# Prompt attention of a hybrid encoder step: the mask of the diagonal block, by a one-row product on TensorE instead of split copies on VectorE

## The chip, the core and the metric

The kernel runs on one core of a Trainium2 chip. A core has five engines that run side by side and meet at semaphores: PE (TensorE, matrix products, with PEld for its weight loads), DVE (VectorE), ACT (ScalarE), POOL (GpSimd) and SP (which issues DMAs here). PE writes its products to PSUM, eight banks of 128 partitions by 512 fp32 numbers; DVE and ACT read them from there. The metric is the time of one execution on the device in microseconds (us), smaller is better.

## The reference

One inference step of one layer. A prompt of 2048 frames (1024 wide) and 32 sample frames pass a token mixer, half retention and half differential attention, and then a squared-ReLU MLP. What matters here is the differential attention of the prompt: 4 heads, each with two maps of 64 features, with a mask that is causal by chunks of 64 frames.

```python
CHUNK = 64
Q_BLOCK = 128

def diff_attention_core(q, k, v, mask, lam, subln_w, lambda_init):
    s = jnp.einsum('bqhd,bkhd->bhqk', q, k).astype(jnp.float32) * (DIFF_DK ** -0.5)
    s = jnp.where(mask[None, None], s, NEG_INF)
    p = jax.nn.softmax(s, axis=-1).reshape(B, DIFF_HEADS, 2, Lq, Lk)
    a = p[:, :, 0] - lam * p[:, :, 1]
    o = jnp.einsum('bhqk,bkhv->bqhv', a.astype(v.dtype), v)
    ...
        mask = kpos[None, :] < (qpos[:, None] // CHUNK + 1) * CHUNK
```

A block of 128 queries sees all keys up to its own 128. In its own (diagonal) block of keys the first 64 queries must not see the last 64 keys; nothing else is masked.

## The kernel before

The program has four phases with a barrier of all engines between them: retention, the projection for the attention (`diff_projection_phase`), the mixer (`mix_phase`: prompt attention, output projection, then the sample frames' attention), and the MLP (`ffn_phase`). All are written out by hand: each engine has its own list of instructions, with semaphore waits in between, and runs it in order. The change touches `mix_phase` alone, and in it the prompt's part.

There the work is split into 64 items: query block t from 0 to 15, head h from 0 to 3, item n = 4t + h. An item's keys are `width(t)` = 128(t+1) columns, cut by `chunks(t)` into pieces of up to 512 for each of the two maps, map 0 and map 1 in turn; the last piece of each map holds the diagonal block. Blocks 0 to 3 have one chunk per map, 4 to 7 two, 8 to 11 three, 12 to 15 four. Per item:

- PE, `scores` (line 1319): a chunk's scores go to one of four banks `SP_` in turn; the bank must have been copied out (semaphore `s_sc`, four chunks back). Map 0 lies on rows 0 to 63 of the array, map 1 on rows 64 to 127.
- DVE, `copies` (lines 1186 to 1192): each chunk goes to `S` in SBUF, with its row maximum. A chunk without the diagonal takes one instruction (line 1186). The last of each map takes three: a memset of the hidden 64x64 corner with -1e30 (line 1189), a copy of the first 64 queries without those columns (1190), and one of the last 64 queries at full width (1192).
- DVE `negmax` (1200), ACT `exps` (1100), then DVE `combine` (1208 to 1215), which weighs the two maps against each other.
- PE, `weigh`: transposes of the combined rows in groups of four key blocks (1335), copied to `AT` by ACT (1123), and the products with V (1349). DVE scales the result (1250).

An item is computed one ahead. In the loop of item n PE first runs the scores of item n+1 up to `ahead` (2, 3, 5 or 6 chunks for one, two, three or four per map), then a quarter of an earlier block's output projection (`pe_quarter`, line 1285; at head 3 before the scores), at head 2 the transposes of the next block's keys and queries (1298), and then `weigh(n)`, in which the remaining chunks of item n+1 stand between transposes and products, one after each group. At head 0 the transposes for the output projection (1269) follow. DVE copies the first half of item n+1's chunks, combines item n, and copies the second half.

Of the kernel before, what the change touches and what calls it, by code (L numbers as in the profile page):

```python
# [9 lines left out]
BF16 = mybir.dt.bfloat16  # L10
ALU = mybir.AluOpType
# [3 lines left out]
P = 128  # L15
CHUNK = 64
# [7 lines left out]
NEG = -1e30  # L24
# [606 lines left out]
def mix_phase(nc, banks, seq, past, dec, x_p, x_s, q_scratch, ret_scratch, k_p, v_p, k_s, v_s,  # L631
# [9 lines left out]
    with phase(nc) as ctx:  # L641
        def sb(name, shape, dt=F32):
            return ctx.enter_context(nc.sbuf_tensor(f"mix_{name}", shape, dt))

        def sem(name):
            return nc.alloc_semaphore(f"mix_{name}")

        SP_, T, O, Y = banks[0:4], banks[4:6], banks[6], banks[7]
        wt = Weights(nc, ctx, "mixw", 2, 8, staged=False)
        KT = sb("KT", [P, 4, seq])  # L650
# [5 lines left out]
        assert nt >= 10  # L656
        wt.raw = [V[:, nt - 8 + 4 * i:nt - 4 + 4 * i, :] for i in range(2)]
        AT = sb("AT", [P, nt, P])
        kn = [sb(f"kn{u}", [P, N]) for u in range(2)]
        qn = sb("qn", [P, N])  # L660
        qTs = [sb(f"qT{u}", [P, 4, P]) for u in range(2)]
# [28 lines left out]
        s_qk = sem("scores_psum")  # L690
        s_sc = sem("scores_sbuf")
# [9 lines left out]
        s_mTp, s_mTh, s_mTl = sem("mixT_psum"), sem("mixT_hi"), sem("mixT_lo")  # L701
        s_yp, s_y = sem("y_psum"), sem("y_sbuf")
        s_sy, s_my, s_ry, s_yn = sem("y_sumsq"), sem("y_meansq"), sem("y_rstd"), sem("y_normed")
        s_lam2 = sem("lambda_second_sum")

        wv = w_out.rearrange("(k p) n -> k p n", p=P)
        kv = k_p.rearrange("(n p) h d -> n p (h d)", p=P)
# [8 lines left out]
        def width(t):  # L716
            return (t + 1) * P
# [31 lines left out]
        def bank_of(use):  # L749
            return T[t_uses[use] % 2]  # L750
# [81 lines left out]
        def d_gpsimd(pool):  # L832
            if D > nt:
                pool.wait_ge(d_av, D - nt)
            nc.gpsimd.memset(AT[:, (D - 1) % nt, :], 0.0).then_inc(d_zero, 1)
            pool.wait_ge(d_mo, 1)
# [154 lines left out]
        with nc.Block() as block:  # L991
# [51 lines left out]
            @block.gpsimd  # L1043
            def _(pool):
                nc.gpsimd.memset(half[:], -0.5).then_inc(s_lamc, 1)
                pool.wait_ge(s_lamc, 1)

                def rstd_o(n):
                    pool.wait_ge(s_mo, n + 1)
                    nc.gpsimd.tensor_tensor(out=ro[n % 2][:], in0=mos[n % 2][:], in1=half[:], op=ALU.pow).then_inc(s_ro, 1)  # L1050

                for n, (t, h) in enumerate(items):
                    rstd_o(n)
                    if h == 0 and t >= 2:
                        rstd_y(pool, t - 2)
                    if h == 1 and t >= 2:
                        residual(pool, t - 2)
                for t in (nt - 2, nt - 1):
                    rstd_y(pool, t)
                    residual(pool, t)  # L1060
                d_gpsimd(pool)
# [93 lines left out]
            def _(dve):  # L1155
# [20 lines left out]
                def copies(n, blocks, first):  # L1176

                    for i, (m, c, w) in enumerate(blocks):
                        t, h = items[n]  # L1180
                        j = qk_first[n] + first + i
                        dve.wait_ge(s_qk, j + 1)
                        src, dst = SP_[j % 4], S[n % 2][m]
                        acc = mx[n % 2][:, m, c // N:c // N + 1]
                        if c + w < width(t):
                            last = nc.vector.tensor_scalar(dst[:, c:c + w], src[:, 0:w], 1.0, None, ALU.mult,  # L1186
                                                           ALU.max, accum_out=acc)
                        else:
                            nc.vector.memset(dst[0:CHUNK, c + w - CHUNK:c + w], NEG)
                            nc.vector.tensor_scalar(dst[0:CHUNK, c:c + w - CHUNK], src[0:CHUNK, 0:w - CHUNK], 1.0,  # L1190
                                                    None, ALU.mult, ALU.max, accum_out=acc[0:CHUNK])
                            last = nc.vector.tensor_scalar(dst[CHUNK:P, c:c + w], src[CHUNK:P, 0:w], 1.0,
                                                           None, ALU.mult, ALU.max, accum_out=acc[CHUNK:P])
                        last.then_inc(s_sc, 1)

                def negmax(n):
                    t, h = items[n]
# [92 lines left out]
            @block.tensor  # L1290
            def _(pe):
                pe.wait_ge(s_ident, 16)

                def transposes(use, src, sem_in, count):
                    wait_free(pe, use)
                    pe.wait_ge(sem_in, count)
                    for k in range(4):
                        last = nc.tensor.transpose(bank_of(use)[:, k * P:(k + 1) * P], src[:, k * P:(k + 1) * P],
                                                   ident[:])
                    last.then_inc(s_ktr, 1)  # L1300

                def kq(t):
                    transposes(("k", t), kn[t % 2], s_kq[t % 2], 16 * (t // 2 + 1))
                    transposes(("q", t), qn, s_q, 16 * (t + 1))

                def scores(n, first, end):

                    if n >= ntot:
                        return
                    t, h = items[n]  # L1310
                    if h == 0 and first == 0:
                        for use in (("k", t), ("q", t)):
                            pe.wait_ge(freed(use), t_uses[use] // 2 + 1)
                    for i, (m, c, w) in list(enumerate(chunks(t)))[first:end]:
                        j = qk_first[n] + i
                        if j >= 4:
                            pe.wait_ge(s_sc, j - 3)
                        rows = slice(m * DK, (m + 1) * DK)
                        nc.tensor.matmul(SP_[j % 4][:, 0:w], qTs[t % 2][rows, h, :], KT[rows, h, c:c + w],  # L1319
                                         start=True, stop=True).then_inc(s_qk, 1)  # L1320

                def weigh(n, ahead):

                    t, h = items[n]
                    gs = groups(t)
                    if h == 0:
                        pe.wait_ge(s_vl[t], 16)

                    def tr(g):  # L1330
                        use = ("A", n, g)
                        wait_free(pe, use)
                        pe.wait_ge(s_A, at_before[n] + g + 1)
                        for i, kb in enumerate(gs[g]):
                            last = nc.tensor.transpose(bank_of(use)[:, i * P:(i + 1) * P],
                                                       S[n % 2][0][:, kb * P:(kb + 1) * P], ident[:])
                        last.then_inc(s_ATp, 1)

                    tr(0)
                    for g in range(len(gs)):  # L1340
                        if g + 1 < len(gs):
                            tr(g + 1)
                        scores(n + 1, ahead + g, ahead + g + 1)
                        if n >= 2 and g == 0:
                            pe.wait_ge(s_osc, n - 1)
                        use = ("A", n, g)
                        pe.wait_ge(freed(use), t_uses[use] // 2 + 1)
                        for kb in gs[g]:
                            last = nc.tensor.matmul(O[:, (n % 2) * HD:(n % 2 + 1) * HD], AT[:, kb, :],  # L1349
                                                    V[:, kb, h * HD:(h + 1) * HD],  # L1350
                                                    start=(kb == 0), stop=(kb == t))
                    last.then_inc(s_o, 1)
                    scores(n + 1, ahead + len(gs), None)

                kq(0)
                scores(0, 0, None)
                for n, (t, h) in enumerate(items):
                    half = len(chunks(items[n + 1][0])) // 2 if n + 1 < ntot else 0
                    ahead = half + (half + 1) // 2
                    if h < 3:  # L1360
                        scores(n + 1, 0, ahead)
                    if h and t:
                        pe_quarter(pe, t - 1, h - 1)
                    if h == 0 and t >= 2:
                        pe_quarter(pe, t - 2, 3)
                    if h == 3:
                        scores(n + 1, 0, ahead)
                    if h == 2 and t + 1 < nt:
                        kq(t + 1)
                    weigh(n, ahead)  # L1370
                    if h == 0 and t:
                        pe_mix(pe, t - 1, 4 * t)
                pe_quarter(pe, nt - 2, 3)
                pe_mix(pe, nt - 1, ntot)
                for q in range(4):
                    pe_quarter(pe, nt - 1, q)
                d_tensor(pe)
# [528 lines left out]
```

## Time and profile before

| | |
|---|---|
| median of three runs | 3355.14 us |
| lowest, highest | 3348.65, 3356.8 us |
| span of the profiled execution | 3353.9 us |
| DVE copies of diagonal blocks (lines 1189 to 1192) in that execution | 147 us busy in 128 blocks |
| prompt attention in that execution | about 854 to 1611 us |

The page doesn't give the profiled execution's own time apart from its span, from the first to the last instruction; what lies around it is judged by the median, 1.2 us above the span. In the tables of the trace, busy time is the time in which an engine ran an instruction; idle time before an instruction is put down to what ended it ("issue" is time in which it waited for nothing that the profile shows). A record of PE's first product after its weights had to be loaded in the open begins at that load. A product of fp32 numbers stands as two records, one for each pass over its columns, so that 320 score chunks are 640 records. A row with "64*128" used 64 rows and 128 columns of the array.

### The profile page before, as it was taken

The page shows a single profiled execution, that of the slowest core. Times are in us where ns is not written, and L with a number is a line of the kernel's source. Part 1 is how long each engine was busy: PE and PEld are TensorE (multiplying, and loading weights), DVE is VectorE, ACT ScalarE, POOL GpSimd, SP SyncE. Part 2 cuts the span into 40 slices and gives each one's busy share as a digit, 9 for nine tenths or more (in the row PEclk, how much of TensorE's full clock was granted, in tenths as well). Part 3 has the DMA queues.
Part 4 walks back from the last instruction along what each step waited for, and adds up shares of the span by engine and source line. Part 5 has one row for each costly group of instructions (what it writes and reads, how often), then busy time and mean ns, then how long its engine had stood idle before and what let it go on. Part 6 is the DMA issues. An engine that isn't in the chain of part 4 may idle for free. (4 is left out here: it accounts for less than half of the span.)

```text
span 3353.9 us, 39557 instructions
## 1 busy us (share of the span) xinstructions
PE 3019.8 (90%) x14974; PEld 2454.3 (73%) x14974; DVE 1545.8 (46%) x3107; ACT 933.4 (28%) x1862; POOL 300.2 (9%) x309
## 2 busy tenths in 40 slices
PE   5999995999578899989767999999986999999997
PEld 4888884888356666666536888888866999889995
DVE  3322223322466666666214444444446444544446
ACT  3222222111344444444323111112223121112212
POOL 0211111111011111000000000000004000000002
PEclk8999997999698998999867999999998999999998
DMA  4110103221311111100433111111123111111112
GB/s 145 32 32 32 32 12 135 75 81 66 112 54 51 51 48 34 43 29 23 154 107 101 51 51 50 38 50 50 50 69 121 51 50 38 50 38 50 38 63 91
DMA packets 106175, 205.01 MB, mean 61 GB/s; under 512 B 11104, under 2 KB 48224, under 8 KB 106080
## 3 DMA queue, kind: packets, MB, share of 16 engines
q1 hardware_dynamic: 103776, 195.35, 17.6%
q0 software_dynamic: 2304, 8.39, 0.7%
q8 instruction: 60, 0.98, 0.1%
q14 instruction: 35, 0.29, 0.0%
HBM read 168.71 MB, written 35.00 MB: 61 GB/s over the span
## 5 line engine op out<-in xcount | busy, mean ns | idle before, releaser
L1791 PE MATMUL bank<-ffn_hTh,ffn_uph 128*128 128x352 f32 (+1 forms) x1280 | 453.7, 354 | 22.8 <-DVE ffn_upl L1677 14.2
L1728 DVE TENSOR_TENSOR ffn_facc<-bank,ffn_facc 128x512 f32<-128x512 f32 x510 | 345.1, 689 | 233.8 <-PE bank L1807 233.3
L1791 PE MATMUL bank<-ffn_hTl,ffn_uph 128*128 128x352 f32 (+1 forms) x1280 | 452.6, 354 | 0.0
L1791 PE MATMUL bank<-ffn_hTh,ffn_upl 128*128 128x352 f32 (+1 forms) x1280 | 452.1, 353 | 0.0
L1807 PE MATMUL bank<-ffn_dnh,ffn_hidh 128*128 128x512 f32 x1088 | 427.5, 393 | 6.0 <-DVE ffn_dnl L1684 3.5
L1807 PE MATMUL bank<-ffn_dnh,ffn_hidl 128*128 128x512 f32 x1088 | 425.8, 391 | 0.0
L1807 PE MATMUL bank<-ffn_dnl,ffn_hidh 128*128 128x512 f32 x1088 | 425.7, 391 | 0.0
L1707 DVE SCALAR_TENSOR_TENSOR ffn_relu<-bank,ffn_relu 128x352 f32<-128x352 f32 (+1 forms) x160 | 94.6, 591 | 504.0 <-ACT ffn_relu L1628 504.0
L1791 PEld LDWEIGHTS bank<-ffn_hTh,ffn_uph 128*128 128x128 f32 x1280 | 243.6, 190 | 48.1 <-DVE ffn_upl L1677 14.5
L1791 PEld LDWEIGHTS bank<-ffn_hTl,ffn_uph 128*128 128x128 f32 x1280 | 243.5, 190 | 23.4
L1791 PEld LDWEIGHTS bank<-ffn_hTh,ffn_upl 128*128 128x128 f32 x1280 | 243.2, 190 | 22.6
L1807 PEld LDWEIGHTS bank<-ffn_dnh,ffn_hidh 128*128 128x128 f32 x1088 | 205.5, 189 | 50.2 <-DVE ffn_facc L1728 4.2
L176 PE MATMUL bank<-retw_whi,retp_hTh 128*128 128x512 f32 x544 | 217.7, 400 | 25.1 <-DVE ret_rope_b L386 15.0
L1628 ACT ACTIVATE ffn_relu<-bank 128x352 f32<-128x352 f32 (+1 forms) x160 | 82.8, 518 | 560.3 <-PE bank L1791 550.0
L1807 PEld LDWEIGHTS bank<-ffn_dnh,ffn_hidl 128*128 128x128 f32 x1088 | 205.3, 189 | 43.4
L1807 PEld LDWEIGHTS bank<-ffn_dnl,ffn_hidh 128*128 128x128 f32 x1088 | 205.5, 189 | 42.3
L1607 ACT ACTIVATE ffn_dnh<-ffn_raw 128x1024 fp32r<-128x1024 f32 x64 | 64.5, 1052 | 605.2 <-PE bank L1807 590.5
L1319 PE MATMUL bank<-mix_KT,mix_qT 64*128 64x512 f32 (+3 forms) x640 | 210.9, 605 | 20.7 <-DVE mix_S L1186 19.4
L176 PE MATMUL bank<-retw_whi,retp_hTl 128*128 128x512 f32 x544 | 214.4, 394 | 0.0
L176 PE MATMUL bank<-retw_wlo,retp_hTh 128*128 128x512 f32 x544 | 214.3, 394 | 0.0
L1349 PEld LDWEIGHTS bank<-mix_V,mix_AT 128*128 128x128 f32 x1088 | 144.3, 209 | 64.8 <-issue 62.1
L1349 PE MATMUL bank<-mix_V,mix_AT 128*128 128x128 f32 x1088 | 162.5, 301 | 28.0 <-ACT mix_AT L1123 27.9
(213 smaller groups left out, 4633.5 us busy)
## 6 DMA issues: line engine op xcount, KB each, us to landing
ffn_raw<-in_w_up_dram SPq DMA_DIRECT2D x64, 512.0 KB, 4.2
ffn_raw<-in_w_down_dram SPq DMA_DIRECT2D x64, 512.0 KB, 4.2
ffnp_x<-x_scratch SPq DMA_DIRECT2D x24, 512.0 KB, 4.1
retp_x<-in_x_prompt_dram SPq DMA_DIRECT2D x16, 512.0 KB, 3.6
retw_raw<-in_w_in_dram SPq DMA_DIRECT2D x8, 1024.0 KB, 5.2
dpp_x<-in_x_prompt_dram SPq DMA_DIRECT2D x16, 512.0 KB, 3.7
mix_xr<-in_x_prompt_dram SPq DMA_DIRECT2D x16, 512.0 KB, 3.6
x_scratch<-mix_xr SPq DMA_DIRECT2D x16, 512.0 KB, 2.7
```

The costliest lines, as they stand in the source:

```text
L176: last = self.nc.tensor.matmul(out, l[:, k, :], r[:, c, k, :], start=(k == 0 and q == 0), stop=(k == kt - 1 and q == 2))
L1319: nc.tensor.matmul(SP_[j % 4][:, 0:w], qTs[t % 2][rows, h, :], KT[rows, h, c:c + w], start=True, stop=True).then_inc(s_qk, 1)
L1349: last = nc.tensor.matmul(O[:, (n % 2) * HD:(n % 2 + 1) * HD], AT[:, kb, :], V[:, kb, h * HD:(h + 1) * HD], start=(kb == 0), stop=(kb == t))
L1607: nc.scalar.activation(dnh[:, i, :], raw[i][:], ACT.Copy).then_inc(s_whi, 1)
L1628: nc.scalar.activation(rh[i % 2][:, 0:w], U[i % s.ru][:, 0:w], ACT.Relu).then_inc(s_r, 1)
L1707: nc.vector.scalar_tensor_tensor(out=rh[i % 2][:, 0:w], in0=U[i % s.ru][:, 0:w], scalar=0.0, in1=rh[i % 2][:, 0:w], op0=ALU.max, op1=ALU.m ...
L1728: nc.vector.tensor_tensor(out=part, in0=Dn[i % s.rd][:], in1=part, op=ALU.add).then_inc(s_add, 1)
L1791: last = nc.tensor.matmul(U[i % s.ru][:, 0:w], l[:, k, f * P:(f + 1) * P], r[:, k, c:c + w], start=(k == 0 and q == 0), stop=(k == 7 and q ...
L1807: last = nc.tensor.matmul(Dn[i % s.rd][:], l[:, f, tile * P:(tile + 1) * P], r[:, f, n * N:(n + 1) * N], start=(f == 0 and q == 0), stop=( ...
```

## The change

The mask becomes part of the product. Two constant rows of bf16 numbers are laid down once by POOL: `early`, with 1 for the first 64 queries and 0 for the last 64, and `hidden_keys`, with -1e30 for 64 keys. After the scores of a chunk with the diagonal block, PE adds the product of the two rows to the last 64 columns of the same bank, so that the hidden corner holds about -1e30; the semaphore for DVE moves to this second product. DVE then copies every chunk by the same one instruction, with the maximum over all 128 rows. PE waits once for the three memsets before the first scores.

```diff
+        early, hidden_keys = sb("early", [1, P], BF16), sb("hidden_keys", [1, CHUNK], BF16)
...
+                nc.gpsimd.memset(early[:, 0:CHUNK], 1.0).then_inc(s_mask, 1)
+                nc.gpsimd.memset(early[:, CHUNK:P], 0.0).then_inc(s_mask, 1)
+                nc.gpsimd.memset(hidden_keys[:], NEG).then_inc(s_mask, 1)
...
-                        if c + w < width(t):
-                            last = nc.vector.tensor_scalar(dst[:, c:c + w], src[:, 0:w], 1.0, None, ALU.mult,
-                                                           ALU.max, accum_out=acc)
-                        else:
-                            nc.vector.memset(dst[0:CHUNK, c + w - CHUNK:c + w], NEG)
-                            nc.vector.tensor_scalar(dst[0:CHUNK, c:c + w - CHUNK], src[0:CHUNK, 0:w - CHUNK], 1.0,
-                                                    None, ALU.mult, ALU.max, accum_out=acc[0:CHUNK])
-                            last = nc.vector.tensor_scalar(dst[CHUNK:P, c:c + w], src[CHUNK:P, 0:w], 1.0,
-                                                           None, ALU.mult, ALU.max, accum_out=acc[CHUNK:P])
-                        last.then_inc(s_sc, 1)
+                        nc.vector.tensor_scalar(dst[:, c:c + w], src[:, 0:w], 1.0, None, ALU.mult, ALU.max,
+                                                accum_out=acc).then_inc(s_sc, 1)
...
-                        nc.tensor.matmul(SP_[j % 4][:, 0:w], qTs[t % 2][rows, h, :], KT[rows, h, c:c + w],
-                                         start=True, stop=True).then_inc(s_qk, 1)
+                        if c + w < width(t):
+                            nc.tensor.matmul(SP_[j % 4][:, 0:w], qTs[t % 2][rows, h, :], KT[rows, h, c:c + w],
+                                             start=True, stop=True).then_inc(s_qk, 1)
+                        else:
+                            nc.tensor.matmul(SP_[j % 4][:, 0:w], qTs[t % 2][rows, h, :], KT[rows, h, c:c + w],
+                                             start=True, stop=False)
+                            nc.tensor.matmul(SP_[j % 4][:, w - CHUNK:w], early[:], hidden_keys[:],
+                                             start=False, stop=True).then_inc(s_qk, 1)
...
                 kq(0)
+                pe.wait_ge(s_mask, 3)
                 scores(0, 0, None)
```

PE in block 3, between two items, before: weighing, then the two score chunks of the next item (512 columns each, one per map), then a quarter of the output projection.

```order
L1335 MATMUL bank<-mix_ident,mix_S 128x128 x3
L1349 MATMUL bank<-mix_V,mix_AT 128x128 x3
L1319 MATMUL bank<-mix_KT,mix_qT 128x512 x2
L1285 MATMUL bank<-mixw_whi,mix_mTh 128x512
L1285 MATMUL bank<-mixw_wlo,mix_mTh 128x512
```

The same place after the change.

```order
L1337 MATMUL bank<-mix_ident,mix_S 128x128 x3
L1351 MATMUL bank<-mix_V,mix_AT 128x128 x3
L1319 MATMUL bank<-mix_KT,mix_qT 128x512
L1321 MATMUL bank<-mix_hidden_keys,mix_early 128x64
L1319 MATMUL bank<-mix_KT,mix_qT 128x512
L1321 MATMUL bank<-mix_hidden_keys,mix_early 128x64
L1281 MATMUL bank<-mixw_whi,mix_mTh 128x512
```

The two chunks, which were neighbours, now have a mask product between them and one behind.

PE inside the weighing of block 15, before: transposes of two groups, a score chunk of the next item with the diagonal block, products with V, and so on.

```order
L1335 MATMUL bank<-mix_ident,mix_S 128x128 x8
L1319 MATMUL bank<-mix_KT,mix_qT 128x512
L1349 MATMUL bank<-mix_V,mix_AT 128x128 x4
L1335 MATMUL bank<-mix_ident,mix_S 128x128 x4
L1319 MATMUL bank<-mix_KT,mix_qT 128x512
L1349 MATMUL bank<-mix_V,mix_AT 128x128 x4
L1335 MATMUL bank<-mix_ident,mix_S 128x128 x4
L1349 MATMUL bank<-mix_V,mix_AT 128x128 x8
```

The same place after the change.

```order
L1337 MATMUL bank<-mix_ident,mix_S 128x128 x8
L1319 MATMUL bank<-mix_KT,mix_qT 128x512
L1321 MATMUL bank<-mix_hidden_keys,mix_early 128x64
L1351 MATMUL bank<-mix_V,mix_AT 128x128 x4
L1337 MATMUL bank<-mix_ident,mix_S 128x128 x4
L1319 MATMUL bank<-mix_KT,mix_qT 128x512
L1321 MATMUL bank<-mix_hidden_keys,mix_early 128x64
L1351 MATMUL bank<-mix_V,mix_AT 128x128 x4
```

Here each of the two chunks stood alone among products of 128 rows, and is now followed by its mask product.

## Rows read from the trace of the kernel before

**Rows 1.** The page: the span and PE's busy time.
```profile
span 3353.9 us, 39557 instructions
PE 3019.8 (90%) x14974; PEld 2454.3 (73%) x14974; DVE 1545.8 (46%) x3107; ACT 933.4 (28%) x1862; POOL 300.2 (9%) x309
```
**Rows 2.** Busy time by stage: query blocks 0-3, 4-7, 8-11, 12-15.
```profile
core 0: us, PE busy (x) PEld busy (x) DVE busy (x) ACT busy (x) POOL busy (x), PEclk, DMA share, GB/s
850.00:990.00 140.00, 88.44 (x394) 61.11 (x394) 79.29 (x290) 58.01 (x165) 14.38 (x20) 0.77 0.27 95
990.00:1155.00 165.00, 146.36 (x699) 102.62 (x700) 106.29 (x352) 74.01 (x180) 20.35 (x24) 0.90 0.14 52
1155.00:1362.00 207.00, 187.52 (x956) 131.52 (x954) 135.92 (x432) 92.65 (x190) 19.99 (x24) 0.92 0.12 41
1362.00:1611.00 249.00, 226.12 (x1187) 154.46 (x1186) 161.92 (x487) 115.88 (x210) 20.66 (x24) 0.96 0.09 31
```
**Rows 3.** Waits, 854 to 1600 us: total us, times, longest.
```profile
DVE mix_S L1189 <- PE bank L1319: 81.1, 60, 3.7
DVE mix_osc L1250 <- PE bank L1349: 72.8, 53, 4.2
...
PEld bank L1319 <- DVE mix_S L1186: 53.1, 56, 3.8
...
PE bank L1335 <- DVE mix_S L1215: 44.4, 21, 10.2
...
PEld bank L1319 <- DVE mix_S L1192: 1.3, 7, 0.3
```
**Rows 4.** Groups by line, 850 to 1611 us: count, busy us, mean ns, idle before.
```profile
L1186 DVE TENSOR_SCALAR_CACHE_REDUCE mix_S<-bank 128x512 f32<-128x512 f32 x192 | 123.4, 686 | 60.2 <-PE bank L1319 60.2
...
L1192 DVE TENSOR_SCALAR_CACHE_REDUCE mix_S<-bank 64x128 f32<-64x128 f32 (+3 forms) x128 | 63.2, 494 | 1.7
L1190 DVE TENSOR_SCALAR_CACHE_REDUCE mix_S<-bank 64x64 f32<-64x64 f32 (+3 forms) x128 | 49.6, 388 | 0.9
...
L1189 DVE MEMSET mix_S<- 64x64 f32 x128 | 14.3, 112 | 81.8 <-PE bank L1319 81.1
...
L1190 DVE DVE_READ_ACCUMULATOR mix_S<-bank 64x1 f32 x128 | 9.5, 74 | 0.0
```
**Rows 5.** Timeline of PE in block 13, head 1: start us, us, what.
```profile
1450.65 0.60 PE L1335 MATMUL bank<-mix_ident,mix_S 128*128 128x128 f32 x4
1451.18 0.70 PE L1319 MATMUL bank<-mix_KT,mix_qT 64*128 64x256 f32 x2
1451.80 1.16 PE L1349 MATMUL bank<-mix_V,mix_AT 128*128 128x128 f32 x8
1452.80 0.38 PE L1335 MATMUL bank<-mix_ident,mix_S 128*128 128x128 f32 x2
1453.02 0.72 PE L1349 MATMUL bank<-mix_V,mix_AT 128*128 128x128 f32 x5
```
**Rows 6.** Timeline of PE in the sample's attention, products of 32 rows.
```profile
1678.85 1.09 PE L956 MATMUL bank<-mix_KT,mix_qT 64*32 64x512 f32 x16
1679.87 0.43 PE L928 MATMUL bank<-mix_ident,mix_kn 32*128 32x32 f32 x4
1680.23 1.38 PE L956 MATMUL bank<-mix_KT,mix_qT 64*32 64x512 f32 x32
```
**Rows 7.** Timeline of PE: two score chunks of block 3, one of block 15.
```profile
970.67 1.13 PE L1319 MATMUL bank<-mix_KT,mix_qT 64*128 64x512 f32 x4
971.73 0.50 PE L1285 MATMUL bank<-mixw_whi,mix_mTh 128*128 128x512 f32 x1
...
1558.54 1.12 PE L1319 MATMUL bank<-mix_KT,mix_qT 64*128 64x512 f32 x2
```
**Rows 8.** Timeline of PE: stalls in block 12 head 0, block 10 head 3, block 5 head 1.
```profile
1371.20 1.13 PE L1349 MATMUL bank<-mix_V,mix_AT 128*128 128x128 f32 x8 [1.39 <-ACT mix_AT L1123]
...
1297.96 1.90 PE L1335 MATMUL bank<-mix_ident,mix_S 128*128 128x128 f32 x8 [1.31 <-DVE mix_S L1215]
...
1040.43 0.47 PE L1285 MATMUL bank<-mixw_whi,mix_mTh 128*128 128x512 f32 x1 [1.03 <-DVE mix_mTl L1145]
```

More of the change, by code:

```diff
@@ L703, in mix_phase @@
         s_sy, s_my, s_ry, s_yn = sem("y_sumsq"), sem("y_meansq"), sem("y_rstd"), sem("y_normed")
-        s_lam2 = sem("lambda_second_sum")
+        s_mask, s_lam2 = sem("mask_rows_ready"), sem("lambda_second_sum")
         wv = w_out.rearrange("(k p) n -> k p n", p=P)
```

## The prediction

> **What bounds the kernel now.** I read the table by stage first, because a whole-span average says nothing about a change that touches one stage. The prompt's attention runs from about 854 to 1611 us; everything before and after it keeps its instructions. In that stage PE is busy 63, 89, 91 and 91% of the four stretches (query blocks 0-3, 4-7, 8-11, 12-15), DVE 57, 64, 66 and 65% [rows 2]. Over the span PE is busy 90% [rows 1]. So from block 4 on PE looks like the pacer, and a step is worth what it does to PE.
>
> Second, the waits of the stage, to see who waits for whom [rows 3]. DVE waits for PE before the copies of diagonal blocks (line 1189) 60 times, 81.1 us, and before scaling a head's output (line 1250) 53 times, 72.8 us; there are 64 heads. DVE is therefore early almost once per head, at two points, and both lie behind the diagonal copies or just ahead of them. PE does wait for DVE too: 53.1 us for score banks freed by whole-block copies (line 1186), 44.4 us for the combined rows (line 1215). But for banks freed by a diagonal copy (line 1192) it waits 1.3 us in all. The work that the change shortens is almost never the work that PE waits for.
>
> Third, PE's own sequence around a diagonal block [rows 5], since the change puts an instruction there. Two transposes follow each other into the next group in 0.22 us (1452.80 to 1453.02): 0.11 us each, with no gap between groups that use all 128 rows of the array. Four transposes from 1450.65 thus end at 1451.09, and eight weighing matmuls that end at 1452.80 began at 1451.92. The 0.83 us between hold one score chunk, which uses 64 rows. A lone pass of 256 columns is worth 0.22 us: from chunk to next group is 0.62 us for two passes of 256 [rows 5] and 1.06 us for two of 512 [rows 7], and half the difference is 0.22. 
>
> The Trainium skill states this as a rule, and against the change: "TensorEngine Tiling (Array Packing)", Key Properties, says that going from one tiling mode to another, not merely to another tile, drains the engine. The trace agrees with 0.195 us a change; a sum without that rule would put a mask at the streaming of 64 columns alone and the whole term below under 5 us.
>
> **The change part by part.** DVE loses a memset, a 64-row copy and its accumulator read per diagonal block: 14.3 + 49.6 + 9.5 = 73.4 us for 128 blocks; the second copy stays, on 128 rows instead of 64 [rows 4]. Width, not rows, sets a copy's time: 128x512 takes 686 ns, and the 64-row copies average 494 ns over four widths up to 512 [rows 4]. Per block that is 0.57 us. On the path I count it at nearly nothing: it lands in the two waits of DVE above, 153.9 us together [rows 3]. If that cover were gone it would be worth up to 73 us, which is the ceiling of any gain. Where it can count is at the fourth head of blocks 0 to 2, where PE waits for the combination and the first diagonal copy stands before it on DVE: 0.25 to 0.45 us less there after the mask's own delay, about 1 us in all.
>
> PE gains 128 masks. The price of one that stands alone: one more mode change, and a matmul of 64 columns. The nearest row for 32-row mode is in the decode stage [rows 6]: four transposes of 32 rows and the change back take 0.36 us (1679.87 to 1680.23). With a change at 0.195 each matmul is 0.04 us; with 0.06 us a matmul the change is 0.12 us. So a mask is 0.18 to 0.235 us; I take 0.20. Outer bounds are 0.11 (the change alone, at its cheapest here) and 0.30 (the same at the half clock, which holds part of the stage: granted 0.90 to 0.96 from block 4 on [rows 2]).
>
> "TensorE: Matmul & The Clock Gate", LDWEIGHTS, in the Trainium skill says a load goes by columns and not by rows, so one row would cost what 128 do, about 107 ns as its estimate; unhidden, that would make a mask 0.30 us and the sum below 3381 us. No row here shows a bf16 load.
>
> Which masks are exposed? Blocks 4 to 15 have 96. PE already stands still at three points of each query block, and a mask ahead of such a point is free [rows 8]: at head 0 the first weighing waits for ACT (1.39 us), at head 3 the first transposes wait for DVE's combination (1.31 us), at head 1 of blocks 4 to 7 the output projection waits for DVE (1.03 us). A head's loop computes the next head's scores. In the loops of blocks 4-7 both masks are within reach of a stall three times in four heads (the second mask at head 0, the first at 1 and 3): 5 of 8 exposed, 20 in four blocks. In those of 8-11 head 0's second and head 3's first are hidden: 6 exposed, 7 in block 11, whose last head already prepares block 12: 25. From block 12 on both diagonal chunks stand inside the weighing and only head 0's first is hidden: 7 exposed, 5 in block 15: 26. The two of block 4's first head, in block 3's loop, are hidden. Sum 71, hidden 25. 71 x 0.20 = **14.2 us**.
>
> Blocks 0 to 3 have one chunk per map, and the two maps use rows 0-63 and 64-127 of the array at once: two chunks of 512 columns take 1.13 us, a lone one 1.12 [rows 7]. A mask between them ends this overlap. A pair then costs two more passes and 0.4 us for two masks: 0.83 us at width 256, 1.05 at 384, 1.26 at 512. Heads that wait for DVE, ACT or a DMA (all of block 0's, and heads 1 and 3) hide it. Five don't: one at 256, two at 384, two at 512, 0.83 + 2.10 + 2.52 = 5.45 us. Less the 1 us above: **4.5 us**.
>
> Three small memsets on POOL and PE's wait for them come before the first scores, while PE still waits 10.2 us for the first combination (the longest wait of line 1335 [rows 3]): nothing. The rest of the program moves by what this stage moves. Sum: +18.7 us. The profiled span is 3353.9 us [rows 1], 1.2 us under the median of 3355.14, so the forecast is 3355 + 19 = **3374 us**.
>
> **Rivals.** *DVE was the late one after all* (faster). PE's stalls for DVE, once or twice in a query block, might each shrink by both copies: 28 stalls (heads 1 and 3 from block 4, four before) x 2 x 0.5 = 28 us, against 18.7. Shorter stalls would also lift the clock: 0.02 more of about 0.93 on some 560 us of streaming is 12 us. Time: 3355 + 19 - 28 - 12 = 3334. Against it: the copies that precede those stalls are whole blocks (line 1186), and 1.3 us is all that line 1192 held up. It decides only if more than 0.7 us of every such stall is diagonal copy. Chance 0.12.
>
> *The masks are nearly free* (same). If the added change costs 0.11 us and the pairs' loss hides behind waits: 71 x 0.11 = 8, less the 1 us at the fourth heads: 3362. For it: the decode row's low reading. Chance 0.20.
>
> *The clock falls with it* (worse). More gaps in PE's stream, no more work: if the granted share drops 0.02, 12 us come on top, and at 0.30 a mask another 7: 3393. Chance 0.13.
>
> That the change doesn't do what it says gets no chance: the added product and the whole copy both stand in the built program.
>
> **How the numbers follow.** The forecast has 0.55, 3362 to 3383 as its own range (a mask at 0.11 us below; at the top 0.235 us with all 96 exposed, 96 x 0.235 + 5.5 = 28). About 0.3%, 10 us, is what can be told from no change: up to 3365 and down to 3345 is "same". Of the forecast's 0.55 I put 0.04 there. Faster 0.12, same 0.20 + 0.04 = 0.24, slower 0.64. The range takes in the free-mask case and the clock case's centre: 3350 to 3394, leaving out the faster rival and the far end of the clock, about 0.18.
>
> **What would show it.** The masks as 128 matmuls of 64 columns with an idle gap on both sides of each, about 0.2 us; score pairs of blocks 1 to 3 no longer at once; DVE's busy time in the stage about 73 us lower and its waits for PE longer by nearly as much; the stage 15 to 25 us longer and both neighbours unchanged. I am wrong if a mask costs under 0.1 us, if DVE's waits do not grow (the time went into the path), or if the granted clock of the stage moves by more than 0.02 either way.

## The result, and the profile after

The changed kernel takes 3373.8 us (median of four executions, 3371.9 to 3374.0), beside 3356.0 for the kernel before on the same chip: a ratio of 1.0066, 95% interval 1.0045 to 1.0087. It is slower. A second measurement, later and beside 23 executions of the kernel before, gave 3371.1 to 3349.9, a ratio of 1.0062 (1.0040 to 1.0083). By the medians the loss is 18 and 21 us, by the ratios 22 and 21. The forecast was 3374 us, slower, and its range 3350 to 3394.

The page of the changed kernel, its span and busy times, answers to [rows 1]:

```profile
span 3369.6 us, 39432 instructions
PE 3057.1 (91%) x15102; PEld 2473.9 (73%) x15102; DVE 1479.7 (44%) x2723; ACT 933.3 (28%) x1862; POOL 298.9 (9%) x312
```

PE has its 128 more matmuls, and DVE has 384 instructions and 66 us less. A kernel whose second busiest engine lost 66 us of work became 21 us slower.

Busy time by stage, as in [rows 2], but cut exactly at the last weighing matmul of the first head and then of blocks 3, 7, 11 and 15. First the kernel before, then the changed one:

```profile
867.37:987.73 120.36, 81.76 (x371) 56.82 (x371) 73.14 (x255) 50.12 (x145) 13.84 (x19) 0.81 0.24 81
987.73:1153.68 165.95, 147.31 (x702) 103.07 (x702) 106.43 (x352) 75.00 (x184) 20.77 (x24) 0.90 0.14 51
1153.68:1361.86 208.18, 188.70 (x958) 132.02 (x958) 136.24 (x432) 93.11 (x193) 20.10 (x24) 0.92 0.12 41
1361.86:1610.57 248.71, 225.84 (x1186) 154.26 (x1186) 161.62 (x485) 116.02 (x210) 20.66 (x24) 0.96 0.09 31
```

```profile
869.10:994.95 125.85, 100.44 (x401) 65.27 (x401) 57.31 (x165) 50.76 (x148) 13.86 (x19) 0.81 0.23 78
994.95:1159.41 164.46, 149.33 (x735) 105.46 (x734) 89.76 (x256) 74.31 (x181) 20.11 (x24) 0.92 0.15 52
1159.41:1370.51 211.10, 192.47 (x991) 134.25 (x990) 120.60 (x336) 95.27 (x195) 20.11 (x24) 0.92 0.12 41
1370.51:1627.87 257.36, 235.03 (x1216) 159.87 (x1216) 146.93 (x395) 114.01 (x208) 20.11 (x24) 0.94 0.09 30
```

Look at the stretch's length and at PEclk, third number from the end. Blocks 0 to 3 grew by 5.5 us at the same granted clock. Blocks 4 to 7 became 1.5 us shorter while their clock rose from 0.90 to 0.92, and blocks 12 to 15 grew by 8.7 us while theirs fell from 0.96 to 0.94. The stage as a whole grew by 15.6 us in these two executions; the clock hides part of the picture from block 4 on, and it will matter below.

The waits, 854 to 1628 us, answer to [rows 3]:

```profile
DVE mix_osc L1246 <- PE bank L1351: 123.8, 57, 6.9
DVE mix_S L1189 <- PE bank L1321: 114.1, 66, 4.6
...
DVE mix_S L1189 <- PE bank L1316: 62.4, 36, 3.5
...
PE bank L1337 <- DVE mix_S L1211: 31.7, 19, 7.5
```

The rows of [rows 3] end at 1600 us, before the last heads are done. Over the whole stage (854 to 1628 us here too) the kernel before has for a head's output:

```profile
DVE mix_osc L1250 <- PE bank L1349: 78.5, 55, 4.2
```

DVE's three large waits for PE (for the masked chunk, for an unmasked chunk, for a head's output) were thus 81.1 [rows 3], 60.2 [rows 4] and 78.5 us; they are 114.1, 62.4 and 123.8 now. They grew by about 80 us: DVE's 66 us, and about the time by which PE's stage became longer. The saved work went into waits.

The mask itself, its load and its product over the stage (count; shortest, median and longest duration in ns; first and last start; rows and columns), and as it stands in block 13, head 1, the place of [rows 5]:

```profile
L1321 PEld LDWEIGHTS bank<-mix_hidden_keys,mix_early x128: 90/91/100, 856.9 to 1613.9; 1*128 1x128 bf16 x128
L1321 PE MATMUL bank<-mix_hidden_keys,mix_early x128: 197/198/231, 856.9 to 1613.9; 1*128 1x64 bf16 x128
```

```profile
1461.59 0.70 PE L1319 MATMUL bank<-mix_KT,mix_qT 64*128 64x256 f32 x2
1462.22 0.20 PE L1321 MATMUL bank<-mix_hidden_keys,mix_early 1*128 1x64 bf16 x1
1462.35 1.16 PE L1351 MATMUL bank<-mix_V,mix_AT 128*128 128x128 f32 x8
```

The duration of one record (198 ns) overlaps its neighbours and is no price. The price is read from starts: from the chunk to the first weighing matmul it was 0.62 us [rows 5] and is 0.76. A mask costs 0.13 to 0.14 us here (1462.22 to 1462.35 is its own step).

And the pair of block 3, the place of [rows 7], which took 1.06 us from its first matmul to the output projection (970.67 to 971.73):

```profile
975.73 1.12 PE L1319 MATMUL bank<-mix_KT,mix_qT 64*128 64x512 f32 x2
976.78 0.20 PE L1321 MATMUL bank<-mix_hidden_keys,mix_early 1*128 1x64 bf16 x1
976.91 1.12 PE L1319 MATMUL bank<-mix_KT,mix_qT 64*128 64x512 f32 x2
977.96 0.20 PE L1321 MATMUL bank<-mix_hidden_keys,mix_early 1*128 1x64 bf16 x1
978.09 0.51 PE L1281 MATMUL bank<-mixw_whi,mix_mTh 128*128 128x512 f32 x1
```

The one record of four matmuls has become two of two, one after the other, with a mask behind each: 2.36 us, 1.30 more.

### The profile page after: what moved, and what is told of

Read it like the earlier page. It is cut to its first block and busy times, and to the rows that moved or that the text cites. A ratio compares the mean times of both kernels' runs of the same rounds, so it can differ in the third digit from the quotient of the medians.

```text
span 3369.6 us, 39432 instructions
## 1 busy us (share of the span) xinstructions
PE 3057.1 (91%) x15102; PEld 2473.9 (73%) x15102; DVE 1479.7 (44%) x2723; ACT 933.3 (28%) x1862; POOL 298.9 (9%) x312
## 5 line engine op out<-in xcount | busy, mean ns | idle before, releaser
L1189 DVE TENSOR_SCALAR_CACHE_REDUCE mix_S<-bank 128x512 f32<-128x512 f32 (+3 forms) x320 | 184.1, 607 | 176.8 <-PE bank L1321 114.1
L176 PE MATMUL bank<-retw_whi,retp_hTh 128*128 128x512 f32 x544 | 217.9, 401 | 25.3 <-DVE ret_rope_b L386 14.7
```

The costliest lines, as they stand in the source:

```text
L176: last = self.nc.tensor.matmul(out, l[:, k, :], r[:, c, k, :], start=(k == 0 and q == 0), stop=(k == kt - 1 and q == 2))
```

## The experiments

The theory: PE is the pacer, a mask costs what the change into a third mode costs, the pairs lose their overlap, and DVE's relief is worth little. The rivals: DVE was the late one; any extra product behind a chunk costs the same, whatever its mode; the loss sits elsewhere than counted. All times are medians, each with the ratio to the kernel before that ran beside it (23 to 29 executions, median 3350 to 3351 us).

**Each half alone.** The first keeps the products and gives DVE its old split copies back; the second has the whole copies and no product, so that its output lacks the mask.

```diff
 pe_half, against the changed kernel (DVE)
-                        nc.vector.tensor_scalar(dst[:, c:c + w], src[:, 0:w], ...)
+                        if c + w < width(t): ...whole copy...
+                        else: ...memset of 64x64, copy of rows 0-63, copy of rows 64-127...
 dve_half, against the kernel before (DVE)
-                        if c + w < width(t): ... else: ...
+                        nc.vector.tensor_scalar(dst[:, c:c + w], src[:, 0:w], ...)
```

> TensorE's half of the change alone: the 128 one-row products are there, and DVE splits the diagonal copies as before (it writes -1e30 into keys that the product has already masked). If the whole loss is the products on PE and DVE's 66 us are worth at most a few, the time is that of the changed kernel or a little above, +16 to +22 us on the kernel before (3372 to 3378). If the lighter DVE had hidden a part of a larger price of the products, it is +27 us or more (over 3383).

Measured: 3382.9 us, ratio 1.0093 (1.0077 to 1.0110): +31 us, by the ratio the second expectation. But this median lies between two groups, where no execution was: three took 3377.5 to 3378.6 us at a mean granted clock of 0.939, three 3387.2 to 3388.9 at 0.935. The three at 0.939 are 17 us above the three of the kernel before that were granted 0.939 beside them (means 3378.2 and 3361.3).

> DVE's half alone: every block is copied whole, no product on TensorE, and the mask is left out. If DVE was early, as the waits say, its 66 us of saved work are worth 0 to 5 us (3351 to 3356). If DVE was the late one at the stalls of PE, 20 us or more are gained (under 3336).

Measured: 3345.8 us, ratio 0.9982 (0.9969 to 0.9994), a gain of 6 us (2 to 10). The rival of 20 us or more falls. But the relief is worth more than nothing. By the medians it looks larger with the masks there than without, 31 against 21 us; at equal clock it does not. There the masks with the old copies cost 17 us, the whole change 13 (worked out below), and DVE's half alone gains 3 (five executions at 0.941 and 0.942, mean 3347.5, against 3350.9 for the 13 of the kernel before): 3 to 4 us either way. Where it lies, the stretch from the first head to the end of block 3 shows. Its busy time with DVE's half alone, then with PE's half alone (the kernel before and the changed one stand in the tables by stage above):

```profile
863.84:979.91 116.07, 82.47 (x371) 57.24 (x371) 57.30 (x165) 50.85 (x148) 13.88 (x19) 0.81 0.25 84
```
```profile
868.67:1005.89 137.22, 108.48 (x402) 70.76 (x401) 72.89 (x255) 50.95 (x147) 13.88 (x19) 0.75 0.21 71
```

And PE's wait for DVE's combination in that stretch (us, times, longest), for the kernel before, DVE's half, PE's half and the changed kernel, in this order:

```profile
PE bank L1335 <- DVE mix_S L1215: 14.7, 6, 2.8
```
```profile
PE bank L1327 <- DVE mix_S L1207: 11.3, 6, 2.5
```
```profile
PE bank L1345 <- DVE mix_S L1219: 8.7, 6, 2.4
```
```profile
PE bank L1337 <- DVE mix_S L1211: 5.2, 5, 2.4
```

The stretch is 120.4, 116.1, 137.2 and 125.9 us. In these blocks each head's scores, copies, exponentials and weighing are short, and PE stands waiting for DVE's combination. DVE's half takes 4.3 us off at the same granted clock, 3.4 of them in this wait; with the masks there, the lighter DVE takes 3.5 off the same wait (8.7 to 5.2). PE's half adds 16.9 us, 11.4 more than the whole change does, but those 11.4 are not DVE's alone: its profiled execution is one of those at 0.935. At 0.75, about 69 of its 137 us were at the lower level of the clock; the changed kernel had about 48 (estimates from the PEclk column). The 4.3 us are about all that DVE's half gains (6 by the ratio, 3 at equal clock). So from block 4 on DVE is nearly free, as the waits said, and in blocks 0 to 3 it is not.

**The order in the pair.** The same products in the same mode, but behind both chunks:

```diff
-                            nc.tensor.matmul(SP_[j % 4][:, w - CHUNK:w], early[:], hidden_keys[:],
-                                             start=False, stop=True).then_inc(s_qk, 1)
+                            masks.append((j, w, rows))
...
+                    for j, w, rows in masks:
+                        nc.tensor.matmul(SP_[j % 4][:, w - CHUNK:w], early[:], hidden_keys[:],
+                                         start=False, stop=True).then_inc(s_qk, 1)
```

> The changed kernel, but the masks of one call of the scores follow its last chunk, so that in blocks 0 to 3 both chunks of a pair stand side by side again and the two masks follow in one stay in the 32-row mode. If the lost overlap of the pairs is the 5.5 us by which blocks 0 to 3 grew, 4 to 5 us come back (3369 to 3370), and the heads 0 and 2 of blocks 2 and 3 lose their growth of 0.9 to 2.7 us to within 0.3. If those heads grew for another reason (the first masks wait for something, or DVE gets the pair later), the time stays at 3374.

Measured: 3354.6 us, ratio 1.0011 (1.0000 to 1.0023). The overlap is back, as the same pair of block 3 shows (from the repeat below): four matmuls in one record again, then both masks in one stay in the third mode, 1.21 us to the projection instead of 2.36.

```profile
967.05 1.13 PE L1320 MATMUL bank<-mix_KT,mix_qT 64*128 64x512 f32 x4
968.11 0.23 PE L1325 MATMUL bank<-mix_hidden_keys,mix_early 1*128 1x64 bf16 x2
968.26 0.50 PE L1281 MATMUL bank<-mixw_whi,mix_mTh 128*128 128x512 f32 x1
```

But 18 us came back where 4 to 5 were expected. So I ran it again beside the changed kernel.

> The changed kernel again, on one chip with the next three, because its masks with the pairs put back side by side were 18 us faster than it, where the lost overlap was put at 4 to 5 and the two traces agree with about 6 in blocks 0 to 3. If the difference is real, this one is again 15 to 29 us above the kernel before. If some of it was the chip or the few executions, it comes out at 5 to 15 us above.

> The same as the run called pair_first, beside the changed kernel. If the pairs' overlap alone is what separates them, it is 4 to 7 us below the changed kernel of this batch. If the cheaper pairs also spare half-clock time (fewer waits of TensorE in blocks 0 to 3, and other places for the half-clock stretches behind them), 12 us or more.

Measured: 3371.1 us, ratio 1.0062 (1.0040 to 1.0083), and 3356.0 us, ratio 1.0013 (1.0001 to 1.0025). The difference, 15 us, is real. In the two traces blocks 0 to 3 account for 7.7 us of it (126.10 and 118.44), blocks 4 to 7, where the code is the same, for 4.3. Here are blocks 4 to 7 of the changed kernel and of this one:

```profile
993.51:1155.14 161.63, 146.62 (x734) 104.64 (x734) 89.84 (x256) 74.28 (x182) 20.16 (x24) 0.93 0.16 53
```
```profile
985.66:1142.99 157.33, 142.66 (x735) 100.09 (x734) 89.84 (x256) 73.08 (x181) 20.13 (x24) 0.96 0.16 54
```

The same products (one record is missing from the first), with a granted clock of 0.96 instead of 0.93. Part of what a cheaper pair gives goes with the clock.

**The clock over whole executions.** Each execution comes with its mean granted clock, so this can be looked at without any profile. Among the 23 executions of the kernel before in that comparison the clock lies between 0.938 and 0.946 and the time between 3363 and 3339 us; a straight line through them falls by 2.7 us for each 0.001. The changed kernel's six executions have 0.939 or 0.940, and a mean of 3371.3 us. The five of the kernel before at 0.939 or 0.940 have a mean of 3358.2. **At the same clock the change costs 13 us.** The other 8 go with the lower clock: the kernel before usually got 0.942 and the changed one never did. The two profiled executions agree: they were granted 0.940 each, and their spans differ by 15.7 us. The version with the pairs side by side has four executions at 0.942, mean 3355.6, against 3348.4 for the six of the kernel before: +7. So of the 15 us that it gives back about 6 are direct, and the rest goes with the clock.

**Early and late blocks apart.** Both halves of the change, in part of the blocks only (elsewhere PE and DVE do as before):

```diff
-                        if c + w < width(t):
+                        if c + w < width(t) or not (t < 4):      # early_masks; late_masks has t >= 4
```

> Both halves of the change in blocks 0 to 3 alone (32 of the 128 diagonal blocks); blocks 4 to 15 are as before. Directly these blocks grew by 5.5 us in the trace. If that were all, it is +4 to +7 us on the kernel before. If the longer pairs also leave TensorE with more half-clock time behind them (the version with the pairs side by side was 15 us faster, of which its trace has 7.7 us in blocks 0 to 3 and 4.3 in blocks 4 to 7, where the code is the same), it is +10 to +14.

> Both halves of the change in blocks 4 to 15 alone; blocks 0 to 3 are as before. 71 exposed masks at the 0.13 us that one takes are 9.2 us, less about 2 us for the lighter DVE: +5 to +9 us on the kernel before. If the products of these blocks carry most of the 21 us that the whole change costs (at the 0.20 us of the prediction they are 14), it is +12 to +16.

Measured: early 3357.2 us, ratio 1.0013 (1.0004 to 1.0022), +4 us (1 to 7); late 3358.8 us, ratio 1.0019 (1.0008 to 1.0029), +6 us (3 to 10). Both are as the direct costs say, and neither carries 12 us or more. At one granted clock it is: early at 0.942, four executions, mean 3357.4, against 3350.9 for the 13 of the kernel before at 0.942, +6.5; late at 0.942, three executions, mean 3359.6, +8.7. Together 15 us, and the whole change had 13 at its clock. At equal clock the parts add up; by the medians they fall short of the whole (6.1 + 7.7 = 14 of 21), and what is missing is about as much as goes with the lower clock, which only the whole change had.

**What a mask costs.** A second one-row product behind each, no further change of mode:

```diff
                             nc.tensor.matmul(SP_[j % 4][:, w - CHUNK:w], early[:], hidden_keys[:],
+                                             start=False, stop=False)
+                            nc.tensor.matmul(SP_[j % 4][:, w - CHUNK:w], early[:], hidden_keys[:],
                                              start=False, stop=True).then_inc(s_qk, 1)
```

> The changed kernel with a second one-row product behind each (it hides the same keys with -2e30). If a mask's price is the change into the third mode and back, the second one adds its streaming only, 0.03 to 0.06 us on 71 exposed ones and on the pairs: 2 to 5 us on the changed kernel. If every one-row product pays the 0.13 us by itself (its load, its drain), 9 us on the exposed ones and 1 to 2 on the pairs: 10 us or more.

Measured: 3372.6 us, ratio 1.0063 (1.0042 to 1.0085), 1.5 us over the changed kernel beside it, which is nothing that can be told apart. The timeline of block 13, head 1:

```profile
1458.82 0.70 PE L1319 MATMUL bank<-mix_KT,mix_qT 64*128 64x256 f32 x2
1459.44 0.20 PE L1321 MATMUL bank<-mix_hidden_keys,mix_early 1*128 1x64 bf16 x1
1459.48 0.19 PE L1323 MATMUL bank<-mix_hidden_keys,mix_early 1*128 1x64 bf16 x1
1459.60 1.16 PE L1353 MATMUL bank<-mix_V,mix_AT 128*128 128x128 f32 x8
```

From chunk to weighing 0.78 us: 0.62 without a mask, 0.76 with one. The second costs 0.02 to 0.04 us, its 64 columns. The other 0.10 of the first is, by difference, the change of mode.

Then the same sum in the modes that PE is in anyway, with 64 or 128 rows of which each carries a 64th or a 128th of -1e30, and with both masks behind the pair, as in the version with the pairs side by side:

```diff
-        early, hidden_keys = sb("early", [1, P], BF16), sb("hidden_keys", [1, CHUNK], BF16)
+        early, hidden_keys = sb("early", [P, P], BF16), sb("hidden_keys", [P, CHUNK], BF16)
...
-                nc.gpsimd.memset(hidden_keys[:], NEG).then_inc(s_mask, 1)
+                nc.gpsimd.memset(hidden_keys[:], NEG / 64).then_inc(s_mask, 1)     # NEG / 128
...
+                        nc.tensor.matmul(SP_[j % 4][:, w - CHUNK:w], early[rows, :], hidden_keys[rows, :],
                                                                      # 128 rows: early[:], hidden_keys[:]
```

> The masks as products of 64 rows on the rows of their own chunk (the same sum, -1e30/64 in each row), behind the last chunk of a call: no third mode, pairs side by side. If the price is the stop for the change of mode (about 0.09 of the 0.13 us seen at a mask), a mask is left with 64 columns, 0.03 us: 96 x 0.03 = 3 us less DVE's 0 to 5, so 3352 to 3360. If any further product between a chunk and its copy costs the 0.13 us (its weights' load, or the later hand-over to DVE), only the pairs' 4 to 5 us come back and the time is 3368 to 3370.

> The masks as products of 128 rows (the same sum, -1e30/128 in each row), behind the last chunk of a call. Nearly every chunk is followed by a 128-row group already, so that the change of mode behind the chunk only comes one product earlier: if the change of mode is the price, a mask costs its streaming alone and the time is that of the 64-row masks, 3344 to 3352 where the kernel before has 3350. If only products on the chunk's own rows are cheap, it is that of the one-row products with the pairs side by side, 3354 to 3358.

Measured: 64 rows 3346.2 us, ratio 0.9979 (0.9966 to 0.9993); 128 rows 3346.4 us, ratio 0.9979 (0.9970 to 0.9989). Both are faster than the kernel before, by about as much as DVE's half alone (0.9982), so the masks cost next to nothing. Block 13, head 1, with 64 rows and then with 128:

```profile
1434.73 0.70 PE L1320 MATMUL bank<-mix_KT,mix_qT 64*128 64x256 f32 x2
1435.26 0.19 PE L1325 MATMUL bank<-mix_hidden_keys,mix_early 64*128 64x64 bf16 x1
1435.38 1.16 PE L1355 MATMUL bank<-mix_V,mix_AT 128*128 128x128 f32 x8
```
```profile
1439.75 0.70 PE L1320 MATMUL bank<-mix_KT,mix_qT 64*128 64x256 f32 x2
1440.38 0.20 PE L1325 MATMUL bank<-mix_hidden_keys,mix_early 128*128 128x64 bf16 x1
1440.41 1.14 PE L1355 MATMUL bank<-mix_V,mix_AT 128*128 128x128 f32 x8
```

From chunk to weighing 0.65 and 0.66 us against 0.62: a mask costs 0.03 to 0.04 us in either mode. The second picture shows where the stop lies, too: 0.63 us from the chunk to the mask (the change from 64 to 128 rows, which the kernel before had at this place as well) and 0.03 from the mask to the weighing. It is the mode and not the rows: 128 rows cost no more than one.

Last, the 64-row mask left directly behind its chunk, so that the second map's chunk is issued after a product that has to wait:

```diff
-                            nc.tensor.matmul(SP_[j % 4][:, w - CHUNK:w], early[:], hidden_keys[:],
+                            nc.tensor.matmul(SP_[j % 4][:, w - CHUNK:w], early[rows, :], hidden_keys[rows, :],
                                              start=False, stop=True).then_inc(s_qk, 1)
```

> The masks as 64-row products on the rows of their own chunk, each right behind its chunk, so that the second map's chunk of a pair is issued after the first map's mask. If TensorE takes products strictly in order, the second chunk waits for the first mask, which waits for the first chunk on the same rows, and the pairs' overlap is lost without a change of mode: heads 0 and 2 of blocks 1 to 3 grow by 0.43 to 0.9 us each, 3 to 4 us on the version with the pairs side by side (3349 to 3354 where that had 3346). If products on other rows pass a waiting one, it equals that version, 3344 to 3348.

Measured: 3347.2 us, ratio 0.9986 (0.9971 to 1.0002), the same as with the pairs put side by side by hand. The pair of block 3:

```profile
965.44 1.13 PE L1319 MATMUL bank<-mix_KT,mix_qT 64*128 64x512 f32 x4
...
966.40 0.20 PE L1321 MATMUL bank<-mix_hidden_keys,mix_early 64*128 64x64 bf16 x2
...
966.53 0.50 PE L1281 MATMUL bank<-mixw_whi,mix_mTh 128*128 128x512 f32 x1
```

All four chunk matmuls run ahead of both masks, though the program has chunk, mask, chunk, mask. So in the changed kernel it is not the mask between the chunks that parts a pair, but its mode.

## Why the prediction came out right

**The direction, the engine and the place: right.** PE is the pacer from block 4 on, the product on PE is the loss, and DVE's relief lands in its waits. What would show it was there: 128 masks of 64 columns, pairs of blocks 1 to 3 one after the other, DVE's busy time 66 us lower (73 said), its waits about 80 us longer, the stage 15.6 us longer (15 to 25 said).

**The sum of 18.7 us is close to the measured 21 because its errors cancel, and that is luck.**

The *price of a mask* was mis-sized: 0.20 us taken, 0.13 measured, between the outer bound of 0.11 and the lower end of 0.18. The step that failed: a whole change at 0.195 us, read around an fp32 chunk between 128 and 64 rows, was added to the streaming. A mask does add a change, but the stop that it adds is 0.10 us. The prediction's own times hold the difference [rows 5]: the transposes end at 1451.09 and the chunk's record begins at 1451.18, the weighing's record begins at 1451.80 and its products at 1451.92. So of 0.195 us about 0.09 are the stop and about 0.1 the load in the open with which such a record begins (estimates from these times). The weighing's load stands there with or without a mask, and a mask's own adds next to nothing: the second of two starts 0.04 us behind the first. The decode row's lower reading of a change, 0.12 us [rows 6], was nearer, though its 0.06 us a matmul was too dear; the bound of 0.11, called the cheapest change, stands in no row. The Trainium skill's rule, "TensorEngine Tiling (Array Packing)", Key Properties, that a change of mode drains the engine, held: with masks in the two modes already in use the cost went from 0.13 to 0.03 us. The Trainium skill's other rule that I weighed ("TensorE: Matmul & The Clock Gate", LDWEIGHTS: a load goes by columns) holds for the record's own length, 91 ns for one row and 94 to 96 for 64 and 128 (not the 107 of the prediction), but that load did not stand in the way: the 0.30 us that it would have made a mask cost did not come.

The *count* held where it can be read. Between the ends of successive heads, where no change of clock falls in between, heads 2 of blocks 8 to 15 took 0.25 to 0.33 us longer and heads 0 of blocks 13 to 15 0.11 to 0.17: two and one exposed masks at 0.13 to 0.16. In blocks 4 to 7 heads 2 grew by 0.11 to 0.19 only, nearer to one mask than to the two that were counted; heads 1 and 3 moved by up to 3.4 us either way and show nothing. So the term is about 71 x 0.13 = 9 us, not 14.2, and the late blocks alone cost +6 (3 to 10).

The *pairs* were right in price (1.26 us said for one of 512 columns, 1.30 measured; heads 2 of blocks 1, 2 and 3 grew by 0.86, 1.10 and 1.31 us, where 0.83, 1.05 and 1.26 were said), and near in sum: 4.5 us said, 5.5 in the trace, +4 (1 to 7) for the early blocks alone. But the sum was right by two errors. Heads 0 of blocks 2 and 3 grew by 2.5 and 2.7 us instead of 1.05 and 1.26. In the trace the first falls in a stretch granted 0.50, 917.7 to 924.5 us, of which PE was busy all 6.8; before, the stretch of that level at this place was 3.4 us long. Against it, *DVE's relief* was put at about 1 us and is worth 4.3 us in these blocks. I read the waits for DVE's combination there as cover for the pairs, and did not ask what the lighter DVE makes of them: 14.7 us become 11.3 without the masks, 8.7 become 5.2 with them.

The *clock* was a rival at 0.13 with 12 us. It did not win, but it took part: 0.9395 instead of 0.9417 over the whole program, with which 8 us of the 21 go by the executions at equal clock. No term of the sum had it. So: masks 5 us too dear, pairs and DVE about right together, clock 8 us not counted.

**The faster rival fell** (DVE's half alone gives 6 us, not 28). **The free-mask rival** fell too: a one-row mask was not far above its 0.11 us, but the pairs' loss did not hide.

What stays open is why the whole change gets the lower clock when neither part does (early and late alone ran at medians of 0.942 and 0.943, the version with the pairs side by side at 0.943), and why the masks with DVE's old copies were granted 0.935 in half of their executions. The profiled executions of the kernel before and the changed one were granted the same 0.940, so their traces cannot show it, and no run here varies the clock by itself: that the lower clock costs the 8 us, and does not only go with them, is not shown.

## What to carry to other kernels

Before putting a small product between large ones, look at its mode and not at its size: the same mask cost 0.13 us with one row and 0.03 with 64 or 128, since the array was in those modes anyway, and padding with rows is the cheaper kernel (0.9986 of the time before with 64 rows and nothing else changed, instead of 1.0062). A pair that runs at once on two halves of the array is lost to a product in another mode between its members, and that was worth more per place (1.3 us) than the product itself. An engine that mostly waits can still be on the path in the short stages at the start; read its waits by stage before calling its relief worthless, and compare executions at equal granted clock before adding up parts or trusting a median of few.

## What the runs showed of the hardware that I had not expected

- A matmul on one half of the rows can start ahead of one that the program has before it on the other half: with the order chunk, mask, chunk, mask in the program both chunks started together (965.44 us) and both masks 0.96 us later. The Trainium skill, "TensorE: Matmul & The Clock Gate", in the section The mechanism of its part on row and column tiling, says that matmuls start and end in program order, without reordering; the starts in this trace do not agree.
- What a change of mode costs is not one figure: 0.195 us for each change around an fp32 chunk [rows 5], of which about 0.1 is a load in the open, and 0.10 us for the change that a one-row product adds.
- Between executions of the kernel before the time moves by 24 us with the mean granted clock (3363 us at 0.939, 3339 at 0.946), as much as by this whole change, and six executions of one kernel (the masks with the old copies) stood in two groups 10 us apart, at 0.935 and 0.939.
